# Attention scores of a hybrid decoder block on half the array's rows, with PSUM banks dealt anew

**Trace summary.** One profiled execution on the slowest core, in us unless ns is written; L12 is line 12 of the kernel. 1 busy time (PEld: TensorE's weight loads), 2 busy tenths in 40 slices (PEclk: granted clock), 3 DMA queues, 4 the chain that ended last, 5 costly groups with the idle time before them and its releaser, 6 DMA issues.

```text
span 986.9 us, 16344 instructions; the slowest of 8 cores (985.6 to 986.9 us)
## 1 busy us (share of the span) xinstructions
PE 949.7 (96%) x5402; PEld 503.7 (51%) x5402; DVE 595.2 (60%) x824; ACT 356.9 (36%) x630; POOL 48.9 (5%) x67
## 2 busy tenths in 40 slices
PE   2899999999999999999999999999999999999997
PEld 1457877476776544444444444444444444444443
DVE  4795155687786443344477438475674848475587
ACT  4785177545776322222233330211102030201443
POOL 2211110102001000000000000000000000000000
PEclk9999999999999999999999999999999999999999
DMA  9973321303241950102394820504022050500034
GB/s 229 316 225 65 46 63 23 66 17 33 46 60 25 199 162 0 23 11 34 71 250 85 133 39 1 86 1 72 14 40 47 1 86 1 86 1 1 22 150 171
DMA packets 37823, 74.02 MB, mean 75 GB/s; under 512 B 22000, under 2 KB 22000, under 8 KB 35696
## 3 DMA queue, kind: packets, MB, share of 16 engines
q0 software_dynamic: 10368, 32.08, 21.3%
q1 hardware_dynamic: 27376, 40.90, 13.7%
HBM read 92.47 MB, written 8.39 MB: 102 GB/s over the span
## 4 chain that ended last, share of the span: by engine, by line
PE 91%; ACT 3%; DMA 2%; issue 2%; DVE 2%; SPq 0%; DVEq 0%; ACTq 0%; POOLq 0%
PE psf L436 67%; PE psf L480 8%; PE psf L484 6%; PE psf L491 3%; PE psf L562 1%; DMA arena<-xh 1%; DMA arena<-w_in 1%; PE psf L514 1%; PE psf L628 1%; ACT arena L759 1%; PE psf L556 1%; PE psf L576 1%; PE psf L594 1%; PE psf L611 1%; PE psf L505 1%
## 5 line engine op out<-in xcount | busy, mean ns | idle before, releaser
L436 PE MATMUL psf<-arena 128*128 128x512 bf16 x3072 | 663.7, 379 | 0.0
L436 PEld LDWEIGHTS psf<-arena 128*128 128x128 bf16 x3072 | 300.4, 98 | 361.5
L880 ACT ACTIVATE arena<-psf 128x512 f32<-128x512 f32 x128 | 76.4, 597 | 309.1 <-PE psf L436 309.1
L1084 DVE SCALAR_TENSOR_TENSOR arena<-psf,arena 128x512 f32<-128x512 f32 x224 | 166.9, 750 | 29.7 <-PE psf L436 10.9
L1072 DVE SCALAR_TENSOR_TENSOR arena<-psf,arena 128x512 bf16<-128x512 f32 x128 | 88.5, 692 | 135.4 <-ACT arena L880 135.4
L480 PE MATMUL psf<-arena 128*128 128x512 bf16 (+1 forms) x480 | 113.6, 378 | 5.3 <-DMA arena<-w_in 4.7
L1042 DVE TENSOR_TENSOR arena<-psf,arena 128x512 f32<-128x512 f32 x64 | 44.3, 692 | 96.6 <-PE psf L436 96.6
L865 ACT ACTIVATE arena<-psf 128x512 f32<-128x512 f32 x64 | 38.1, 597 | 118.4 <-PE psf L436 118.4
L836 ACT ACTIVATE arena<-arena 128x512 bf16<-128x512 f32 (+1 forms) x98 | 59.8, 618 | 29.5 <-DVE arena L1004 18.7
L480 PEld LDWEIGHTS psf<-arena 128*128 128x128 bf16 x480 | 45.2, 98 | 49.3 <-issue 7.8
L484 PE MATMUL psf<-arena 128*128 128x256 bf16 x552 | 65.9, 273 | 0.0
(11 more groups left out here) (74 smaller groups left out, 474.2 us busy)
## 6 DMA issues: line engine op xcount, KB each, us to landing
arena<-xh SPq DMA_DIRECT2D x48, 512.0 KB, 12.9
arena<-w_m POOLq DMA_DIRECT2D x16, 1024.0 KB, 13.4
arena<-w_in POOLq DMA_DIRECT2D x20, 512.0 KB, 10.2
y<-arena SPq DMA_DIRECT2D x15, 512.0 KB, 2.6
arena<-w_out POOLq DMA_DIRECT2D x1, 2048.0 KB, 19.4
arena<-btab SPq DMA_DIRECT2D x3, 512.0 KB, 3.9
arena<-w_po POOLq DMA_DIRECT2D x4, 384.0 KB, 6.7
arena<-gmix_b SPq DMA_DIRECT2D x1, 512.0 KB, 8.9
```

What stands on the lines that cost most here:

```text
L436: inst = pe.matmul(o, lhsT=l, rhs=r, start=i == 0, stop=i == len(pairs) - 1)
L880: act.activation(out=rtmp[no % 2], in_=w512(ps), func=AF.Relu).then_inc(relu_done, 1)
L1084: dve.scalar_tensor_tensor(out=hbuf[s][:, hs], in0=w512(full(dve, key)), scalar=r2[:, s:s + 1], in1=hbuf[s][:, hs], op0=ALU.mult, op1=ALU. ...
```

**Timings so far.**

| what | value |
|---|---|
| time, median of 3 runs | 989.38 us (989.14 to 990.97) |
| the profiled execution | 988.85 us, span 986.9 us on the slowest core |
| TensorE matmul busy (PE) | 949.7 us, 96% of the span, 5402 matmuls |
| VectorE (DVE), ScalarE (ACT) busy | 595.2 us (60%), 356.9 us (36%) |
| chain that ended last, by engine | PE 91%, ACT 3%, DMA 2% |
| granted clock | 0.998 to 0.999 on all 8 cores |

**Reference program.**

```python
h = x                                    # (1, 16384, 1024)
u = rmsnorm(h, norm_mix_g)
q, k, v, pz, ga, gp = split(u @ w_in)    # q, k, v: 12 heads of 64
# three groups of 4 heads, (window, dilation) = (128,1), (512,4), (2048,16):
s = (q . k) / 8 - slope * dilation * steps    # causal band of 128 steps, in blocks of 128 x 256
p = exp(s);  o = p @ v                        # the groups are merged by their softmax sums
a = merged_groups(o)                          # (16384, 256)
p = pool_branch(pz)                           # trailing means over 2, 4, 8, 16 tokens, a linear map
h = h + (sigmoid(ga) * (a @ w_att_out) + sigmoid(gp) * (p @ w_pool_out)) @ w_out
h = h + square(relu(rmsnorm(h, norm_mlp_g) @ w_mlp_in)) @ w_mlp_out
return rmsnorm(h, norm_final_g)
```

**Modification.**

`Q2` holds the queries of two heads one above the other (head `hh` in the rows 64 `hh` to 64 `hh` + 63), without zeros. A score matmul now takes 64 rows of keys and queries of one head, with half the moving columns; the two matmuls of a pair of heads follow each other and write to two neighbouring banks. A score tile takes a pair of banks, (0, 1) or (2, 3), the products have bank 4 alone, and the chains keep 5, 6, 7. VectorE reads both banks with one instruction. The queries are read out of PSUM by one instruction of 128 rows in place of two of 64, and GpSimd's filling with zeros is gone.

```diff
-SB = (0, 1, 2)
-PVB = (3, 4)
+PVB = (4,)
+SB = (0, 2)
...
-        psf = [es.enter_context(nc.psum_tensor("psf%d" % i, [128, 512], F32)) for i in range(8)]
+        psum = es.enter_context(nc.psum_tensor("psum", [128, 8 * 512], F32))
+        psf = [psum[:, i * 512:(i + 1) * 512] for i in range(8)]
...
-        Qz = {gi: V(q_at[gi], 16 * KB, BF16, "p (h t) -> p h t", h=4) for gi in q_at}
+        Q2 = {gi: V(q_at[gi], 8 * KB, BF16, "p (c t) -> p c t", c=2) for gi in q_at}
...
+        def scores_full(e, key):
+            b, _ = at[key]
+            full(e, key)
+            e.wait_ge(second_full[b // 2], score_turn[key])
+            return psum[:, b * 512:(b + 2) * 512].rearrange("p (h n) -> p h n", h=2)
...
-                def key_block(c, r, j):
-                    return K[:, c, r * (nb + 1) + j, :]
+                def key_block(hh, c, r, j):
+                    return K[64 * hh:64 * hh + 64, c, r * (nb + 1) + j, :]
...
                         if len(js) == 2:
-                            for i, (j, m) in enumerate(((nb, nb), (0, 1))):
-                                inst = pe.matmul(ps[:, i * 256:(i + 1) * 256], lhsT=key_block(p, r, j),
-                                                 rhs=Q[:, 2 * p:2 * p + 2, qb + (m - 1) * 128:qb + m * 128], start=True, stop=True)
+                            cuts = ((nb, nb, nb), (0, 1, 1))
                         else:
-                            j = js[0]
-                            lo, hi = max(j, 1), min(j + 1, nb)
-                            n = 256 * (hi - lo + 1)
-                            inst = pe.matmul(ps[:, 0:n], lhsT=key_block(p, r, j),
-                                             rhs=Q[:, 2 * p:2 * p + 2, qb + (lo - 1) * 128:qb + hi * 128], start=True, stop=True)
-                        inst.then_inc(ps_full[at[key][0]], 1)
+                            cuts = ((js[0], max(js[0], 1), min(js[0] + 1, nb)),)
+                        o = 0
+                        for j, lo, hi in cuts:
+                            n = 128 * (hi - lo + 1)
+                            for hh in range(2):
+                                inst = pe.matmul(psf[first_bank + hh][:, o:o + n], lhsT=key_block(hh, p, r, j),
+                                                 rhs=Q[64 * hh:64 * hh + 64, p, qb + (lo - 1) * 128:qb + hi * 128], start=True, stop=True)
+                                if j == cuts[-1][0]:
+                                    inst.then_inc(ps_full[first_bank] if hh == 0 else second_full[first_bank // 2], 1)
+                            o += n
...
-                out = []
-                for hh in range(2):
-                    rows = slice(64 * hh, 64 * hh + 64)
-                    dst = Qz[gi][rows, 2 * c + hh, :].rearrange("p (r i) -> p r i", r=d)[:, :, n * T:n * T + n]
-                    out.append((rows, dst, lambda ps: ps[:, 0:512].rearrange("p (i r) -> p r i", r=d)))
-                return out
+                dst = Q2[gi][:, c, :].rearrange("p (r i) -> p r i", r=d)[:, :, n * T:n * T + n]
+                return [(slice(0, 128), dst, lambda ps: ps[:, 0:512].rearrange("p (i r) -> p r i", r=d))]
```

More of the change, by code:

```diff
@@ L397, in build @@
         gmlp_in, gfin_in = sem("gmlp_in"), sem("gfin_in")
-        eps_set, ones_set, zero_set = sem("eps_set"), sem("ones_set"), sem("zero_set")
+        eps_set, ones_set = sem("eps_set"), sem("ones_set")
+        second_full = [sem("second_full%d" % i) for i in range(2)]
         squared, logged, rstd_done, xn_done, uthl_done = sem("squared"), sem("logged"), sem("rstd_done"), sem("xn_done"), sem("uthl_done")
@@ L425, in emptied @@
                 e.wait_ge(ps_done[b], n)
+        def scores_full(e, key):
[3 more added lines that the diff above has]
+            return psum[:, b * 512:(b + 2) * 512].rearrange("p (h n) -> p h n", h=2)
+        score_turn = {}
+        for key in at:
+            if key[0] == "s":
+                score_turn[key] = 1 + sum(at[k][0] == at[key][0] for k in score_turn)
         def claim(e, key):
@@ L532, in pe_program @@
                 d, nb = DIL[gi], blocks(gi)
-                Q, K, Vg = Qz[gi], KT[gi], Vb[gi]
+                Q, K, Vg = Q2[gi], KT[gi], Vb[gi]
                 t0 = first_tile[gi]
-                def key_block(c, r, j):
-                    return K[:, c, r * (nb + 1) + j, :]
+                def key_block(hh, c, r, j):
+                    return K[64 * hh:64 * hh + 64, c, r * (nb + 1) + j, :]
                 for slot in range(SLOTS[gi]):
@@ L549, in pe_program @@
                             emptied(pe, group_chains(gi))
-                            pe.wait_ge(zero_set, 4 if gi == 2 else 8)
+                            if gi == 2:
+                                emptied(pe, [k for k in INPUT if at[k][0] in (1, 3)])
                         key = ("s", gi, slot)
-                        ps = claim(pe, key)
+                        first_bank = at[key][0]
+                        claim(pe, key)
                         qb = r * nb * 128
                         if len(js) == 2:
-                            for i, (j, m) in enumerate(((nb, nb), (0, 1))):
-                                inst = pe.matmul(ps[:, i * 256:(i + 1) * 256], lhsT=key_block(p, r, j),
-                                                 rhs=Q[:, 2 * p:2 * p + 2, qb + (m - 1) * 128:qb + m * 128], start=True, stop=True)
-                        else:
-                            j = js[0]
-                            lo, hi = max(j, 1), min(j + 1, nb)
-                            n = 256 * (hi - lo + 1)
-                            inst = pe.matmul(ps[:, 0:n], lhsT=key_block(p, r, j),
-                                             rhs=Q[:, 2 * p:2 * p + 2, qb + (lo - 1) * 128:qb + hi * 128], start=True, stop=True)
-                        inst.then_inc(ps_full[at[key][0]], 1)
+                            cuts = ((nb, nb, nb), (0, 1, 1))
+                        else:
+                            cuts = ((js[0], max(js[0], 1), min(js[0] + 1, nb)),)
[8 more added lines that the diff above has]
+                            o += n
                     for u in units_in(gi, slot):
@@ L576, in pe_program @@
                                     inst = pe.matmul(ps[:, h * 128:(h + 1) * 128], lhsT=Vg[:, j * 16 + u, V_COL[h]:V_COL[h] + 128],
-                                                     rhs=pT[:, i * 256 + (h % 2) * 128:i * 256 + (h % 2) * 128 + 128],
+                                                     rhs=pT[:, (h % 2) * 256 + i * 128:(h % 2) * 256 + i * 128 + 128],
                                                      start=i == 0, stop=i == 1)
@@ L590, in pe_program @@
                                     elif j == 4:
-                                        o, q, n = 384, hh * 128, 128
+                                        o, q, n = 384, hh * 256, 128
                                     else:
-                                        o, q, n = 0, 256 + hh * 128, 128
+                                        o, q, n = 0, hh * 256 + 128, 128
                                     inst = pe.matmul(ps[:, o:o + n], lhsT=Vg[:, j * 4 + r, V_COL[h]:V_COL[h] + 128], rhs=pT[:, q:q + n],
@@ L632, in pe_program @@
             pe.wait_ge(ptab_in, 64)
+            emptied(pe, [("s", 0, n) for n in range(len(TILES[0]))])
             emptied(pe, [k for k in BESIDE[0] if k[0] == "pz"])
@@ L994, in dve_program @@
                         key = ("s", gi, slot)
-                        ps = full(dve, key)
+                        ps = scores_full(dve, key)
                         if no >= NST:
@@ L998, in dve_program @@
                         tab = btab[gi][:, 2 * p:2 * p + 2, :]
[L999 to L1004, removed]
+                        if len(js) == 2 or 0 < js[0] < blocks(gi):
+                            dve.tensor_tensor(out=sT[no % NST].rearrange("p (h q) -> p h q", h=2), in0=ps[:, :, 0:256], in1=tab,
                                               op=ALU.add).then_inc(ps_done[at[key][0]], 1)
@@ L1008, in dve_program @@
                             dve.tensor_tensor(out=sT[no % NST][:, 0:256].rearrange("p (h q) -> p h q", h=2),
-                                              in0=ps[:, 0:256].rearrange("p (h q) -> p h q", h=2), in1=tab[:, :, q:q + 128],
+                                              in0=ps[:, :, 0:128], in1=tab[:, :, q:q + 128],
                                               op=ALU.add).then_inc(ps_done[at[key][0]], 1)
@@ L1148, in set_ones @@
                 pool.wait_ge(ones_set, 2 * n + 2)
[L1150 to L1157, removed]
             pool.dma_start(out=ident_b, in_=ident_d).then_inc(ident_in, 16)
@@ L1162, in pool_program @@
             weights(1)
-            zero_rows(2)
-            pool.wait_ge(zero_set, 4)
             pool.wait_ge(xn_done, 12)
@@ L1179, in pool_program @@
             pool.wait_ge(uthl_done, 1)
-            zero_rows(1)
             for i in range(7, 10):
@@ L1183, in pool_program @@
             full(pool, ("pv", 2, 15, 0))
-            pool.wait_ge(zero_set, 8)
```

**Effect.** The kernel now needs 3.0% more time.

The changed kernel takes 1019.73 us against 989.33 us before, a ratio of 1.0301 (95% interval 1.0281 to 1.0322): 30.4 us slower, where about 14 us slower had been forecast.

The account below looks back on a forecast made before the run. The prediction took TensorE to bound the attention stages and summed 989.4 us, less 7 for the scores, plus 22 for the second product bank, to about 1004 us; it predicted 1003 us, range 995 to 1012.

Parts of the forecast that it names:

- loss of 22 us for the second product bank: Groups 1 and 0: a unit's second product tile waits for VectorE's read of the first; sixteen units, some 22 us lost.
- gain of 7 us for the scores: Score matmuls of two heads overlap on separate row halves: at most about 9.5 us gained, 7 us with weight loads.
- if the two heads' matmuls run at once, each pair takes half: Score matmuls: overlapping pairs save 0.1 us at each of 54 and 0.05 at each of 84, about 9.5 us at most.
- Without any overlap near 1012: Score matmuls: if the two heads' matmuls did not overlap at all, the kernel would take near 1012 us.
- two pairs of banks would do for the scores: Score tiles: two pairs of banks in place of three banks should rarely wait, as only two buffers stand behind them already.
- The read-outs and zero fills: Query read-outs and zero fills saved by the change: claimed to lie off TensorE's path, with no gain counted.

**Why the prediction was right in one term and wrong in the other.**

The change made the kernel 30.4 us slower (989.33 to 1019.73 us). The prediction, 1003 us, had added a loss of 22 us for the second product bank to a gain of 7 us for the scores.

**Main cause: the second of two product tiles waits for its bank.** In the groups 1 and 0 each unit fills two product tiles back to back, and with one bank the second cannot start until VectorE has read the first. One product bank in place of two in the kernel before, and nothing else changed, made it 24.8 us slower (988.88 to 1013.66 us), most of the 30.4 us of the whole change. In the changed kernel TensorE idles 12.1 us in eight waits of group 1 and 8.8 us in eight waits of group 0. The prediction had seen this and had sized it at 22 us, from VectorE's score addition (0.68 us) and its reading of the tile behind it (1.04 us in group 1, 0.65 in group 0). That term held, in its mechanism too.

**The step that failed: "if the two heads' matmuls run at once, each pair takes half", counted as a gain of 7 us.** The condition was true and the conclusion false. Two half-row matmuls do run at once: the second of a pair starts 3 to 4 ns after the first, with full rows 109 ns for 256 columns. But the tile does not release TensorE sooner (the next full-row matmul starts some 0.215 us after the scores, against 0.218 us with full rows): the half that the columns save, 0.11 us, is spent on the step back to full rows. And 0.096 us more is lost ahead of it, at 95 of 98 score tiles. With full rows the weights of the scores are loaded 0.1 to 0.2 us before they are used, under the running chain matmul; with half rows the load starts less than 0.01 us before the score matmul. Going back to full rows with everything else of the change kept took 1010.07 us against 1019.73; with a second product bank in both, 997.98 against 1006.11. So half rows cost 8 to 10 us, about 0.08 to 0.10 us for each of 98 score tiles; the trace has 9.1 us. In place of -7 the term was some +9: these 16 us are nearly the whole of the 16.7 us between the forecast of 1003 us and the result. That nothing more is left is partly luck: two things that the sum lacked, some 4 us of other waits that vanished and some 4 us of lower clock on the slowest core (both below), nearly cancel.

The Trainium skill, in the page "TensorEngine Tiling (Array Packing)", section "Key Properties", says that a change of the tiling mode, and not just of the tile, drains TensorE. The trace agrees with it: four half-row weight loads follow each other within 0.11 us, and about 0.1 us is lost at each of the two borders with full-row matmuls, of which this kernel has a pair at every score tile. The forecast priced the matmuls and not the borders.

The border could have been priced from the kernel before. It has a few matmuls of 96 rows and 64 columns, and the prediction read from two of them that matmuls on parts of the array overlap. The rows just ahead of these two show what getting there cost:

```profile
267.61 0.27 PE L491 MATMUL psf<-arena 128*128 128x256 bf16 x1
267.81 0.14 PEld L505 LDWEIGHTS psf<-arena 96*64 96x64 bf16 x4 [0.32 <-issue]
```

The load starts with its matmul at 267.81, 0.20 us after a chain matmul of 256 columns, which another full-row matmul follows after 0.109 us.

**"Without any overlap near 1012" was no worst case.** The prediction took equal time for the scores as its upper bound; the borders made the path with overlap slower than that, and 1019.73 us lies above the whole range.

**Waits that vanished.** The two costs alone add to 24.8 + 9 = 34 us, and 30.4 were measured. Before, TensorE waited 2.2 us (group 2) and 1.1 us (group 0) for exponentials and 1.4 us for chain read-outs; of these, 0.3 us is left on core 3 of the changed kernel. The prediction left that out; it is worth some 4 us. That a slower TensorE finds the others done is an inference. With it the sum closes on core 3: 23.5 us for the breaks between product tiles, from start to start, and 9.1 us ahead of the scores, less 4.4 us of other waits, are the 28.2 us by which the attention grew.

**The granted clock on some cores.** The slowest core took 1017.4 us where undisturbed cores took 1013 to 1014, and the time of the kernel goes by the slowest. On core 2 there are two stretches at a low clock (start:end, length, busy of PE, PEld, DVE, ACT, POOL, then the granted clock):

```profile
188.00:192.00 4.00, 2.25 (x16) 1.10 (x14) 2.92 (x4) 1.55 (x3) 0.00 (x0) 0.97 0.67 133
192.00:196.00 4.00, 4.00 (x16) 1.52 (x15) 1.44 (x2) 0.00 (x0) 0.00 (x0) 0.61 0.00 0
...
334.00:338.00 4.00, 2.11 (x29) 1.61 (x27) 2.49 (x5) 1.43 (x4) 0.00 (x0) 1.00 0.00 0
338.00:342.00 4.00, 4.00 (x37) 2.41 (x32) 3.82 (x6) 3.46 (x6) 0.00 (x0) 0.57 0.02 4
```

On core 2's timeline six chain matmuls, which take 1.47 us from the first start to the last end elsewhere, take nearly twice that in the first of these stretches:

```profile
192.39 2.77 PE L494 MATMUL psum<-arena 128*128 128x512 bf16 x6
```

Each stretch follows 4 us in which TensorE was busy for little more than half, because of the waits, and each is mostly at the lower level, 1.2 GHz. A mean clock of 0.61 and of 0.57 over 4 us is 1.6 and 1.7 us of lost full-speed time, together 3.3 of the 4.4 us between cores 2 and 3. With the second product bank the clock was 0.998 to 0.999 on every core of the profiled execution; with one product bank in the kernel before it fell to 0.996 on four cores. So the low stretches come with the product waits, but the waits do not settle which core gets one: core 3 has the same waits and none. The prediction had counted the waits and not this.

**Other points.** That two pairs of banks would do for the scores held: on core 3 of the changed kernel the waits ahead of score matmuls come to 0.2 us in all. The read-outs and zero fills were rightly left off the path: the first score starts 0.7 us earlier in the mean of the cores.

**What to carry to other kernels.**

Price a matmul on part of the array with its two borders to full-array matmuls: here about 0.1 us each, where the overlap of the two heads saved 0.11 us a tile and so paid for one of the two. Half-row matmuls would have to be gathered into longer runs to pay (which was not tried). Before a pool of buffers shrinks to one, look whether anything fills two of them back to back: the loss is then the whole read-out with all that its engine has queued ahead of it, once for each pair, and it falls on the engine that bounds the kernel. With all banks in use, a bank is moved and not won: giving one back to the products took the chains' third, and only 13.6 of about 25 us returned.

**What the runs showed of the hardware that was not expected.**

Half-row matmuls of two heads overlap in the array, 3 to 4 ns from start to start, and still left TensorE no sooner free, with 0.21 us from their start to the next full-row matmul. A full-row weight load was issued 0.21 us ahead of its use, under a full-row matmul; a half-row one was not (0.42 us without a load, then 0.01 us ahead). And core 2, behind one wait of 1.8 us and behind two of 0.9 us each, ran at a mean granted clock of 0.61 and 0.57 over 4 us, while core 3 with the same waits stayed at 1.00.
